# Loading a block's token rows by an indirect gather behind the weight stream, instead of by two plain transfers ahead of it

## The edit

The two plain transfers of `xs` at the head of the weight queue go, so that the weights are the first transfers. GpSimd makes the row numbers 256 + 2p + n of both halves (`iota`), TensorE spreads the row of valid slots over the partitions, and VectorE subtracts 256 where a slot is valid, so that the number of a blank slot is out of bounds and its row is not loaded. VectorE sets both halves of `xs` to zero first. GpSimd then issues two indirect transfers, half 1 first, and the transfer of `wg` behind them.

```diff
+        x_rows = x_seq.rearrange("p n d -> (p n) d")
+        slot_row, x_idx = stat[:, 13:15], mst[:, 0, 0:2].bitcast(U32)
...
         def _(sp):
-            for n in range(2):
-                sp.dma_start(xs[:, n, :], x_seq[:, n, :]).then_inc(x_in[n], 16)
             for n in range(B_END * UPB):
...
             pool.memset(eps_t[:], EPS).then_inc(eps_set, 1)
+            pool.iota(slot_row, [[1, 2]], base=2 * P, channel_multiplier=2, allow_small_or_imprecise_dtypes=True).then_inc(slot_set, 1)
...
+            pool.wait_ge(x_rows_set, 1)
+            for n in (1, 0):
+                pool.wait_ge(x_blank, 2 - n)
+                pool.indirect_dma_start(
+                    out=xs[:, n, :], out_offset=None, in_=x_rows,
+                    in_offset=bass.IndirectOffsetOnAxis(ap=x_idx[:, n:n + 1], axis=0),
+                    bounds_check=2 * P - 1, oob_is_err=False
+                ).then_inc(x_in[n], 16)
             pool.dma_start(wg[:], w_if).then_inc(wg_in, 16)
...
             pe.wait_ge(ones_set, 1)
+            for n in range(2):
+                mm = pe.matmul(PS[:, 1, 2 * n:2 * n + 2], valid[0:1, n * P:(n + 1) * P], ones[0:1, 0:2], start=True, stop=True)
+            mm.then_inc(valid_mm, 1)
...
+            for n in (1, 0):
+                dve.memset(xs[:, n, :], 0.0).then_inc(x_blank, 1)
+            dve.wait_ge(slot_set, 1)
+            dve.wait_ge(valid_mm, 1)
+            dve.scalar_tensor_tensor(x_idx, PS[:, 1, 0:4].rearrange("p (n c) -> p n c", c=2)[:, :, 0], -2.0 * P, slot_row, ALU.mult, ALU.add
+                                     ).then_inc(x_rows_set, 1)
             dve.wait_ge(half_mm, 1)
```

More of the change, by code:

```diff
@@ L300, in block_program @@
         x_in = [sem(f"x_in{i}") for i in range(2)]
+        slot_set, valid_mm, x_blank, x_rows_set = sem("slot_set"), sem("valid_mm"), sem("x_blank"), sem("x_rows_set")
         masks_mm, masks_set, ones_set, half_mm, near_set = (
```

## The program it belongs to

```python
xn = rms_norm(x, norm1_w)
proj = xn @ w_in                      # q, k, v, gates of two mixers
hm = mlstm_mixer(...)                 # causal, chunks of 64, running state
ha = swa_sink_attention(...)          # window of 128 tokens
y = sigmoid(g_m) * (hm @ w_proj_m) + sigmoid(g_a) * (ha @ w_proj_a)
x = x + y @ w_out
x = x + peer(rms_norm(x, norm2_w), ...)   # top-16 of 128x128 experts, 8 heads
```

## Baseline

| | before |
|---|---|
| time, median of 3 runs (lowest to highest) | 708.32 us (707.07 to 709.97) |
| the profiled execution: its own time / span of its slowest core | 708.66 us / 706.5 us (core 0) |
| spans of cores 0 to 7 | 706.5, 698.1, 701.3, 700.4, 700.9, 698.4, 703.2, 698.0 us |
| busy share of the span: PE, DVE, ACT, POOL | 83%, 84%, 64%, 17% |
| moved by DMA on core 0 | 235.20 MB, mean 333 GB/s |
| mean granted TensorE clock of core 0 | 0.913 |

### Its profile

The page is one execution under the profiler, slowest core; times in us unless marked ns, Lnnn a source line. Parts: engine busy times, 40 slices in busy tenths (PEclk is TensorE's granted clock), DMA queues, the critical chain, the costliest instruction groups (busy, mean ns, idle before and its releaser), DMA issues.

```text
span 706.5 us, 8724 instructions; the slowest of 8 cores (698.0 to 706.5 us)
## 1 busy us (share of the span) xinstructions
PE 584.1 (83%) x2968; PEld 399.8 (57%) x2968; DVE 592.6 (84%) x893; ACT 451.4 (64%) x629; POOL 118.3 (17%) x98
## 2 busy tenths in 40 slices
PE   1699899999878989999797997989849789756185
PEld 1567688778656656679774554433426665336120
DVE  3999798898898999899868887889798989859950
ACT  2887977686857978989776876777746771013000
POOL 1000000010010000000010000001055477258740
PEclk9999999999989999999987998999969857789579
DMA  8999999999999999999999999999999999999996
GB/s 256 338 327 345 343 343 344 319 337 348 340 337 325 323 346 338 340 349 329 346 334 342 349 331 342 339 340 345 339 329 328 337 331 320 334 332 344 345 332 251
DMA packets 34219, 235.20 MB, mean 333 GB/s; under 512 B 5391, under 2 KB 5407, under 8 KB 5607
## 3 DMA queue, kind: packets, MB, share of 16 engines
q1 hardware_dynamic: 24048, 174.34, 72.9%
q0 software_dynamic: 9968, 60.25, 25.1%
q10 hardware_dynamic: 160, 0.07, 0.1%
HBM read 245.97 MB, written 0.26 MB: 349 GB/s over the span
## 4 chain that ended last, share of the span: by engine, by line
PE 35%; DVE 28%; DMA 22%; issue 7%; ACT 6%; another core or an unknown queue 1%; POOL 0%; POOLq 0%; DVEq 0%; SPq 0%; ACTq 0%
DMA raw<-in_units 14%; DVE wlo L1393 10%; PE PS L891 6%; PE PS L892 5%; DMA raw<-in_expert_u,eidx 3%; PE PS L901 3%; ACT whi L547 3%; PE PS L902 3%; DVE raw L1753 3%; DMA gx<-in_expert_v,vidx 3%; PE PS L946 3%; PE PS L886 2%; PE PS L888 2%; PE PS L887 2%; DVE gx L1753 2%
## 5 line engine op out<-in xcount | busy, mean ns | idle before, releaser
L1393 DVE TENSOR_TENSOR wlo<-raw,whi 128x1024 fp32r<-128x1024 f32 x328 | 389.1, 1231 | 38.1 <-ACT whi L547 20.2
L547 ACT ACTIVATE whi<-raw 128x1024 fp32r<-128x1024 f32 x328 | 333.7, 1054 | 102.0 <-DMA raw<-in_units 31.2
L891 PE MATMUL PS<-whi,xt 128*128 128x512 f32 x288 | 121.4, 422 | 11.9 <-DVE wlo L1393 11.9
L892 PE MATMUL PS<-wlo,xt 128*128 128x512 f32 x288 | 115.3, 400 | 0.0
L891 PEld LDWEIGHTS PS<-whi,xt 128*128 128x128 f32 x288 | 55.2, 192 | 32.3 <-DVE wlo L1393 13.8
L901 PE MATMUL PS<-whi,heads_t 128*64 128x512 f32 x128 | 58.0, 453 | 4.3 <-DVE wlo L1393 4.2
L892 PEld LDWEIGHTS PS<-wlo,xt 128*128 128x128 f32 x288 | 55.3, 192 | 9.1
L902 PE MATMUL PS<-wlo,heads_t 128*64 128x512 f32 x128 | 54.2, 424 | 0.0
L946 PEld LDWEIGHTS PS<-const,ev 128*128 128x128 f32 (+1 forms) x272 | 36.7, 204 | 23.2 <-ACT ev L642 12.5
L946 PE MATMUL PS<-const,ev 64*128 64x32 f32 (+2 forms) x272 | 38.4, 286 | 13.4 <-ACT ev L642 9.3
L464 POOL TENSOR_TENSOR kt<-kt,sig 128x1024 f32<-128x1024 f32 x2 | 6.4, 3180 | 192.3 <-ACT sig L624 192.3
(11 more groups left out here) (409 smaller groups left out, 906.8 us busy)
## 6 DMA issues: line engine op xcount, KB each, us to landing
raw<-in_units SPq DMA_DIRECT2D x164, 1024.0 KB, 12.2
xs<-in_x_seq SPq DMA_DIRECT2D x2, 1024.0 KB, 9.1
raw<-in_expert_u,eidx POOLq DMA_INDIRECT x17
x<-in_x_own POOLq DMA_DIRECT2D x1, 256.0 KB, 8.0
out<-ev SPq DMA_DIRECT2D x1, 256.0 KB, 2.0
raw<-in_expert_v,vidx POOLq DMA_INDIRECT x14
gx<-in_expert_u,eidx POOLq DMA_INDIRECT x9, 18.9
gx<-in_expert_v,vidx POOLq DMA_INDIRECT x9, 18.6
```

Source lines behind the costliest of these rows:

```text
L547: act.activation(whi[:, u % HI, :], raw[:, n % RAW, (u % 2) * HW:(u % 2 + 1) * HW], ACT.Copy).then_inc(hi_made, 1)
L891: pe.matmul(PS[:, b % 2, :], x, vh, start=first, stop=False)
L892: mm = pe.matmul(PS[:, b % 2, :], x, vl, start=False, stop=last)
L1393: dve.tensor_tensor(wlo[:, u % LO, :], raw[:, n % RAW, (u % 2) * HW:(u % 2 + 1) * HW], whi[:, u % HI, :].bitcast(F32), ALU.subtract).then_ ...
```

## On the chip

The kernel now needs 1.7% more time.

The changed kernel takes 719.66 us (median of 5, 719.2 to 720.09); before it was 707.85 us (median of 5, 706.72 to 709.97). The ratio is 1.0169, 95% interval 1.0154 to 1.0184: 11.8 us slower. In a few executions of some kernels one die ran slower by some per cent; the ratios leave these out, so they can differ a little from the quotients of the medians. The slowest core of the profiled execution is core 6 with a span of 718.4 us (703.2 before); core 0 went from 706.5 to 715.7 us.

The account below looks back on a forecast made before the run. The prediction took the always busy DMA engines and, in the head, the point where tokens can be scaled as bounds. Core 6 at 703.2 plus 7 us gives about 710, plus 2.2 gives 712, trimmed to 711 us, range 705 to 716.

Parts of the forecast that it names:

- What bounds the kernel: Whole kernel: DMA engines busy for a share of 1.00 at 335 to 340 GB/s; in the head, stream waits for token scaling.
- The preparation: Before the gathers: blanks, small matmul and row numbers about 5.5 us, two issues of 1.78 us each, to 7.3 and 9.1.
- the landing of the rows: Head, cores 6 and 7: 2 MB at half of 335 GB/s take about 12.5 us, half 0 lands near 20 us.
- 7 us for the sharing and the preparation together: Head of cores 6 and 7: starts at about 22 us instead of 15.2; core 6 goes from 703.2 to about 710.
- Core 0 as before or 1 us later: Core 0's head: half 1 lands near 12 to 14 us; saved 4.5 us turn idle, span stays near 706 to 707.
- Some of the 7 us may be taken up by full buffers: Core 6's late head: buffers already full of weights absorb some of the delay, so 711 us instead of 712.
- The other side, 704 us,: Stream keeps its early start, core 0 keeps its 4.5 us, full cores lose 1 or 2; faster by over 0.5%: 0.14.

## Review

### Why the prediction was wrong

The main cause of the measured 11.8 us: the token rows share the DMA engines with seven queued weight units, so they are all there at 25.7 us instead of 12.8 on core 6, the slowest; next to nothing can be multiplied or freed before that, the weight buffers fill, and the DMA engines, which are busy all the rest of the time, stand idle. The moment from which core 6 can scale and turn its tokens, the head's start, came at 27.7 us instead of 15.2. With the weight queue held until the rows had landed it was 19.3 us: so 8.4 of the 12.5 us are due to the weights beside the rows, and 4.1 to the preparation and the gather themselves. Up to 60 us the core moved 14.3 MB instead of 18.3, which is 11.7 us of transfers.

- **What bounds the kernel: right.** I said that lost DMA time is not won back and that the stream can't run ahead of the head. From 60 to 500 us core 6 moves 338 GB/s before and 337 after. The missing time lies between 30 and 60 us, where the DMA share falls to 0.40 and then 0.66 (0.94 and 0.99 before).
- **The preparation: right.** I put the row numbers at 5.5 us and the ends of the two issues at 7.3 and 9.1; they came at 5.3, 7.3 and 8.6.
- **The step that failed: the landing of the rows, and in it the wait between the issue and the first bytes.** I put the last row at 20 us on cores 6 and 7: the end of the first issue, 7.3 us, plus 2 MB at half of 335 GB/s, 12.5 us; with that a head 7 us late. The last row was used at 25.7 us, and the head was 12.5 us late. The larger part of the miss is a term that I put at nothing without a reason: the gather's first packet came between 11.0 and 11.5 us, some 4 us after the issue's end. The smaller part is the rate: from there to 25.7 us the row queue moved 151 GB/s of 324, not 167, and took about 14.5 us instead of 12.5. So the half share nearly held, and the start did not. The kernel before had a sign of it: on core 6 its transfer of `wg`, whose issue by GpSimd ended at 3.2 us, had its first packet between 7.5 and 8.0 us. With the plain transfers issued first of all beside the weights, with no preparation and first bytes by 3 us, the head was still 6.7 us late by the sharing, so 7 us for the sharing and the preparation together was too little.
- **Core 0 as before or 1 us later: wrong.** I took its landing from its bytes: half 1, with 64 of 128 rows, at 12 to 14 us. It came at 19.6 us, and the half without any row at 22.9. When the same gather ran with no weights beside it they came at 12.2 and 12.4 us. So next to the weights a half is late in the main for another reason than its bytes: 64 rows took as long as the 128 of core 6 (19.3 us), and no rows at all still 3.3 us more. My reading is that the blank rows take turns too; no run isolates it. Leaving them out saved 1.5 MB and brought core 0's head forward by 3 us (28.0 us with the plain transfers of all rows from the same queue, 24.9 with the gather), and its span still grew from 706.5 to 715.7 us.
- **"Some of the 7 us may be taken up by full buffers": wrong.** That took 1 us off where nothing was to be taken: on core 6 a head 12.5 us late left the core 11.7 us of transfers short by 60 us, and its span 15.2 us longer.
- **The other side, 704 us,** needed the cores whose 256 slots are all real to lose only 1 or 2 us. All cores of the profiled pair grew, by 4.9 us (core 3) to 16.4 us (core 7).

The direction, slower, was right, and for the reason given, though the largest chance, 0.44, was on a time within 0.5%. The indirect form of the transfer was not the cause: with plain transfers from the same queue at the same place the kernel took 1.0185 of the time before, against 1.0169. Holding the weight queue at two units until the rows had landed gave 1.0087, which gets half of the loss back; holding it from its first unit gave 1.0145, as the first unit could then be used only at 23.9 us on core 6. No variant was faster than the kernel before.

The Trainium skill, in "DMA: Bandwidth & Descriptors", section "Queues, rings and completion order", says that each DMA engine goes round between the queues that have work, a packet at a time. The trace agrees in the shares: from 11 to 25.7 us on core 6 the weight queue has 51.5% of the engines' time and the row queue 46.6%, on 344 and 322 packets.

What stays open is why the gather's first bytes come some 4 us after its issue beside the weights. With the weight queue held, the same issue had its first packet between 8.0 and 8.5 us, about 1 us after the issue's end, and 0.40 MB moved by 10 us.

### What to carry to other kernels

In a kernel whose DMA engines are always busy, look at which transfer the first work waits for, and issue it ahead of the stream and on the same queue: a large stream started earlier only fills its buffers and then stops, and holding the stream back for a transfer that comes late costs time too. Estimate such a transfer by when its first bytes can flow and by the traffic that takes turns with it, not by its own bytes; blank rows that are skipped save less time than bytes while another queue is full. And count the delay of the head in full when the buffers behind it are the limit, as no later stretch gives it back.

### What the runs showed of the hardware

- Beside a full weight queue the first bytes of a transfer issued from GpSimd came some 4 us after its issue: 3.2 to between 7.5 and 8.0 us for `wg` in the kernel before, 7.3 to between 11.0 and 11.5 for the gather of the changed kernel. With no weights queued the same gather needed about 1 us.
- A row that is out of bounds still costs a packet. Up to 60 us the row queue of the changed kernel had 336 packets on core 6, with 2.23 MB, and 336 on core 0, with 0.66 MB and 192 blank rows. From 15 to 20 us core 0's row queue took 24.1% of the engines' time for 0.35 MB in 169 packets; by core 6's 43.9% for 0.79 MB in the same stretch, 0.35 MB of whole rows would take about 19% (an estimate):

```profile
DMA packets 354, 1.70 MB, mean 339 GB/s; under 512 B 139, under 2 KB 139, under 8 KB 155
q1 hardware_dynamic: 185, 1.34, 77.0%
q0 software_dynamic: 169, 0.35, 24.1%
```

- Rows of 8 KB gathered with nothing beside them moved at 279 GB/s from 10 to 15 us; the weights that followed them alone had 308 and 301 GB/s in the two stretches from 20 to 30 us, and 335 later (60 to 500 us):

```profile
q0 software_dynamic: 186, 1.39, 99.8%
```

- Small transfers ahead on the same queue weigh more than their bytes when a stream runs beside: with 71 KB of tables in front, the first half of the rows was used at 19.5 us, and without them at 12.2 (on another chip), though it was issued only 1 us later. The tables' own packets show it: beside the weights they were under way until after 10 us, and with the weight queue held they had all moved by 3 us.
